# Two token blocks share the first pass over the streamed FFN weights, and the conditioning rows move to other queues

**Trace summary.** One profiled execution on the slowest core, in us unless ns is written; L12 is line 12 of the kernel. 1 busy time (PEld: TensorE's weight loads), 2 busy tenths in 40 slices (PEclk: granted clock), 3 DMA queues, 4 the chain that ended last, 5 costly groups with the idle time before them and its releaser, 6 DMA issues.

```text
span 3198.7 us, 43059 instructions; the slowest of 8 cores (3181.9 to 3198.7 us)
## 1 busy us (share of the span) xinstructions
PE 2906.9 (91%) x13840; PEld 1249.8 (39%) x13840; DVE 1126.5 (35%) x1832; ACT 1546.0 (48%) x2539; POOL 67.5 (2%) x146
## 2 busy tenths in 40 slices
PE   0799999979989989999998998999999999989997
PEld 0344444434434434344343343334334333423343
DVE  1434433334333344344344244225224322521243
ACT  0221422323224354545546655664775677498631
POOL 1000000000000000000000000000000000000000
PEclk9999999989999979999999999999999999999998
DMA  9946329887783354345344335226224322612253
GB/s 208 228 104 178 122 81 197 140 175 163 162 180 92 109 148 120 118 126 179 108 138 148 94 110 169 86 87 197 67 90 149 125 73 65 199 52 68 77 175 112
DMA packets 124533, 417.21 MB, mean 130 GB/s; under 512 B 14688, under 2 KB 20832, under 8 KB 118752
## 3 DMA queue, kind: packets, MB, share of 16 engines
q1 hardware_dynamic: 90432, 300.14, 31.3%
q0 software_dynamic: 13152, 82.86, 13.9%
q10 hardware_dynamic: 20736, 31.47, 3.4%
HBM read 410.75 MB, written 72.37 MB: 151 GB/s over the span
## 4 chain that ended last, share of the span: by engine, by line
PE 80%; DMA 8%; ACT 6%; issue 4%; DVE 2%; ACTq 0%; SPq 0%; DVEq 0%; POOL 0%; POOLq 0%
PE pb L436 17%; PE pb L343 16%; PE pb L361 10%; PE pb L448 9%; PE pb L505 7%; PE pb L483 5%; PE pb L419 5%; DMA ada_late<-ada 4%; PE pb L556 3%; PE pb L396 3%; ACT pt L806 2%; DMA ada_early<-ada 2%; DMA wsl<-sin 2%; PE pb L384 2%; PE pb L330 2%
## 5 line engine op out<-in xcount | busy, mean ns | idle before, releaser
L806 ACT ACTIVATE pt<-pb,biasT 128x512 bf16<-128x512 f32 (+3 forms) x1152 | 686.3, 651 | 314.5 <-PE pb L483 198.7
L436 PE MATMUL pb<-hF,wsl 128*128 128x512 bf16 x2816 | 732.0, 382 | 6.6 <-DVE sg L1079 5.5
L436 PEld LDWEIGHTS pb<-hF,wsl 128*128 128x128 bf16 x2816 | 259.4, 98 | 327.9 <-issue 67.6
L674 ACT ACTIVATE sl<-pb 128x512 bf16<-128x512 f32 x176 | 105.2, 597 | 538.1 <-PE pb L343 514.6
L361 PE MATMUL pb<-actT,wd 128*128 128x512 bf16 x1408 | 318.0, 387 | 42.5 <-DVE actT L961 42.4
L505 PE MATMUL pb<-pt,Vc 128*128 128x512 bf16 (+3 forms) x1152 | 336.9, 370 | 20.9 <-ACT pt L806 14.0
L448 PE MATMUL pb<-actT,wsl 128*128 128x512 bf16 x1408 | 343.7, 379 | 0.3 <-DVE actT L1087 0.3
L343 PE MATMUL pb<-hT,W1g 128*128 128x512 bf16 x1408 | 337.5, 382 | 6.1 <-ACT hT L638 5.8
L1079 DVE SCALAR_TENSOR_TENSOR sg<-th,pb 128x512 bf16<-128x512 f32 x176 | 121.0, 688 | 607.7 <-ACT th L775 538.2
L343 PE MATMUL pb<-hT,W1u 128*128 128x512 bf16 x1408 | 334.4, 380 | 0.0
L483 PE MATMUL pb<-qT,KT 64*128 64x512 bf16 (+3 forms) x1152 | 217.6, 374 | 71.0 <-ACT pt L806 26.4
(11 more groups left out here) (126 smaller groups left out, 2142.0 us busy)
## 6 DMA issues: line engine op xcount, KB each, us to landing
wsl<-sin SPq DMA_DIRECT2D x88, 512.0 KB, 5.5
wsl<-s2g SPq DMA_DIRECT2D x88, 512.0 KB, 3.8
wsl<-s2u SPq DMA_DIRECT2D x88, 512.0 KB, 3.7
ada_late<-ada ACTq DMA_DIRECT2D x96, 256.0 KB, 9.3
wsl<-s2d SPq DMA_DIRECT2D x64, 384.0 KB, 3.1
wd<-s1d SPq DMA_DIRECT2D x56, 384.0 KB, 16.5
wsl<-s2d SPq DMA_DIRECT2D x64, 320.0 KB, 2.9
wd<-s1d SPq DMA_DIRECT2D x56, 320.0 KB, 5.1
```

The source lines that it names most:

```text
L436: mm = e.matmul(ps[:], wv[:, kc, (fc % 2) * 128:(fc % 2 + 1) * 128], hF[:, kc, :], start=(kc == 0), stop=(kc == 7))
L806: e.activation(pt[(2 * s + half) % 6][:, n0:TB], ps[:, n0:TB], AF.Exp, bias=biasT[:, kb, h:h + 1], scale=0.125).then_inc(a_p, 1)
```

**Old kernel.**

| what | value |
|---|---|
| runs (us) | 3207.52, 3219.93, 3350.47; median 3219.93 |
| profiled execution: span of the slowest core | 3198.7 us |
| time that goes with it | 3207.5 us (the run next above that span, by 8.8 us) |
| TensorE busy | 2906.9 us, 91% of the span |
| first FFN | up to 1115.9 us of the span |
| all 8 cores | 3181.9 to 3198.7 us, granted clock 0.975 to 0.979 |

**Task.**

```python
mod = jax.nn.silu(c) @ ada_w + ada_b            # ada_w: 1024 x 9216, float32
(sh1, sc1, g1, sh2, sc2, g2, sh3, sc3, g3) = jnp.split(mod, 9, axis=-1)
h = rmsnorm(x, norm1_g) * (1 + sc1) + sh1
x = x + 0.5 * g1 * ((silu(h @ w_gate1) * (h @ w_up1)) @ w_down1)   # 1024 -> 2816 -> 1024
h = rmsnorm(x, norm2_g) * (1 + sc2) + sh2
x = x + g2 * hybrid_mixer(h)                    # attention heads and conv groups
h = rmsnorm(x, norm3_g) * (1 + sc3) + sh3
x = x + 0.5 * g3 * ((silu(h @ w_gate2) * (h @ w_up2)) @ w_down2)
out = rmsnorm(x, final_g)
```

**Change tried.** Six things are edited.

- Blocks 0 and 1 run as a pair: two column tiles of block 0, the same two of block 1, and so on; block 1 has its own `hT1`, `act1a` and `act1b`. Then the down groups of the first half alternate between the two blocks; those of the second half run block by block. Blocks 2 to 7 run one after the other as before. Block 2's and block 3's norm work moves to the end of the block ahead of them.
- Rows 0 to 47 come in 12 pieces of 1 MB (four rows each), in SyncE's queue: two pieces, `x` of block 0, six pieces, `x` of block 1, four pieces. Some of their slots lie in the space of `W1g` and `W1u`.
- POOL starts `load_w1` only when 20 rows are done; the tenth and fourteenth pieces wait for 32 and 48 rows. The down weights' first half passes through 4 slots in the pair.
- Rows 48 to 79 are used in column tiles 2 to 13 of block 2, rows 80 to 143 over 88 tiles from block 3 on. POOL issues their loads (`load_row`), with 5 slots.
- POOL also takes over the stores of the second norm (`store_h2`) from ScalarE.
- The 54 conversions start with tile 2 of block 2 and are spread over 126 tiles.

The core of the diff (of the three `ffn1_pair`, that of ScalarE stands here):

```diff
+NROW = 5
...
+        ORDER = [(b, fc) for p in range(NFC // 2) for b in range(2) for fc in (2 * p, 2 * p + 1)]
+        ORDER += [(i, fc) for i in range(2, NB) for fc in range(NFC)]
+        fpos = {key: q for q, key in enumerate(ORDER)}
+        DOWN = [(b, 0, dc) for dc in range(8) for b in range(2)]
+        DOWN += [(b, 1, dc) for b in range(2) for dc in range(8)]
...
+        def rows_at(q):
+            if 6 <= q < 14:
+                return range(32 + 2 * (q - 6), 34 + 2 * (q - 6))
+            if 46 <= q < 58:
+                return range(48 + 32 * (q - 46) // 12, 48 + 32 * (q - 45) // 12)
+            if 66 <= q < 154:
+                return range(80 + 64 * (q - 66) // 88, 80 + 64 * (q - 65) // 88)
+            return range(0)
...
             pe.wait_ge(p_const, N_CONST)
+            norm_stats("n1", 0)
             for n in range(4):
                 mod_half(n)
-            norm_stats("n1", 0)
-            for i in range(NB):
+            ffn1_pair()
+            for i in range(2, NB):
                 ffn1(i)
...
+            def ffn1_pair():
+                for p in range(NFC // 2):
+                    for b in range(2):
+                        silu(b, 2 * p)
+                        if p == 0 and b == 0:
+                            for dc in range(8):
+                                square("n1", 1, dc)
+                            rstd("n1", 1)
+                            h1(1)
+                        silu(b, 2 * p + 1)
+                for dc in range(8):
+                    square("n1", 2, dc)
+                rstd("n1", 2)
+                h1(2)
...
-            load_x(0)
             load_ada(0)
             load_ada(1)
+            load_x(0)
+            for c in range(2, 8):
+                load_ada(c)
             load_x(1)
-            load_ada(2)
+            for c in range(8, 12):
+                load_ada(c)
             keep_d1(0)
             keep_d1(1)
-            for i in range(1, NB):
+            for dc in range(10):
+                if dc < 8:
+                    store_x1_part(dc)
+                if dc >= 2:
+                    sp.wait_ge(d_xc[dc - 2], 16)
+                    load_x_part(2, dc - 2)
...
-            for u in range(2, 12):
-                load_w1(u)
-            cast_d1(0)
-            for u in range(12, 22):
-                load_w1(u)
+            gp.wait_ge(v_ada, 20)
+            for u in range(22):
+                if u == 10:
+                    gp.wait_ge(v_ada, 32)
+                if u == 14:
+                    gp.wait_ge(v_ada, 48)
+                load_w1(u)
+                if u == 11:
+                    cast_d1(0)
             cast_d1(1)
-            for c, (name, out_ap, in_ap) in enumerate(todo):
-                t = 3 * NFC + 86 * c // len(todo)
-                gp.wait_ge(pe_done, G.end[("u1", t // NFC, t % NFC)])
-                conv(name, out_ap, in_ap)
...
+            for q in range(44, 176):
+                i, fc = ORDER[q]
+                for k in rows_at(q):
+                    if k + NROW < 144:
+                        load_row(k + NROW)
+                f0 = 17 if i == 2 else 8
+                if f0 <= fc < f0 + 4:
+                    store_h2(i - 1, 2 * (fc - f0))
+                    store_h2(i - 1, 2 * (fc - f0) + 1)
+                while c < len(todo) and 46 + 126 * c // len(todo) <= q:
+                    gp.wait_ge(pe_done, G.end[("u1", i, fc)])
+                    conv(*todo[c])
+                    c += 1
```

More of the change, by code:

```diff
@@ L192, in build_program @@
         pbanks = [st.enter_context(nc.psum_tensor(f"pb{k}", [128, 512], F32)) for k in range(8)]
-        d_w1 = [sem(f"d_w1{k}") for k in range(22)]
+        d_w1 = [sem(f"d_w1{k}") for k in range(11)]
         d_wc1 = [sem(f"d_wc{k}") for k in range(NSLOT1)]
@@ L201, in build_program @@
         d_vecs, d_ccol, d_adab = sem("d_vecs"), sem("d_ccol"), sem("d_adab")
[L202 to L204 removed]
+        d_ada = [sem(f"d_ada{k}") for k in range(12)]
+        d_adg = [sem(f"d_adg{k}") for k in range(NROW)]
+        d_xc = [sem(f"d_xc{k}") for k in range(8)]
         d_x = [sem(f"d_x{k}") for k in range(2)]
@@ L335, in ffn1 @@
                     for fc in range(f0, f0 + nf):
[L336 to L347, removed]
+                        gate_up(i, fc)
+                        if fc == (12 if i == 2 else 5):
                             norm_stats("n2", i - 1)
-                        if fc == 20:
+                        if fc == 20 and i > 2:
                             norm_stats("n1", i + 1)
                     for dc in range(8):
[L352 to L362, removed]
+                        down(i, h, dc)
+                        if i == 2 and h == 1 and dc == 3:
+                            norm_stats("n1", 3)
             def gn_conv(i, n):
@@ L632, in h1 @@
             def h1(i):
-                if i > 0:
-                    act.wait_ge(pe_done, G.end[("u1", i - 1, NFC - 1)])
+                if i > 1:
+                    act.wait_ge(pe_done, G.end[("u1", 0 if i == 2 else i - 1, NFC - 1)])
+                hx = hT1 if i == 1 else hT
                 for dc in range(8):
@@ L661, in h3, with silu @@
                              scale=1.0).then_inc(a_h3, 1)
[L663 to L667, removed]
+            def silu(i, fc):
+                q = fpos[(i, fc)]
+                ps = group(("g1", i, fc))
+                act.wait_ge(v_act, q - 2)
+                e.activation(sl[q % 3][:], ps[:], AF.Silu).then_inc(a_silu, 1)
@@ L669, in ffn1 @@
             def ffn1(i):
+                s0, r0, h0 = (8, 13, 16) if i == 2 else (1, 6, 7)
                 for fc in range(NFC):
[L671 to L678, removed]
@@ L679, in ffn1 @@
-                    if i > 1 and fc == 6:
-                        rstd("n2", i - 1)
[L681 to L687, removed]
+                    silu(i, fc)
+                    if s0 <= fc < s0 + 4:
+                        square("n2", i - 1, 2 * (fc - s0))
+                        square("n2", i - 1, 2 * (fc - s0) + 1)
@@ L688, in ffn1 @@
+                    if fc == r0:
+                        rstd("n2", i - 1)
+                    if h0 <= fc < h0 + 4:
+                        h2(i - 1, 2 * (fc - h0))
+                        h2(i - 1, 2 * (fc - h0) + 1)
+                    if i > 2 and 16 <= fc <= 19:
                         square("n1", i + 1, 2 * fc - 32)
                         square("n1", i + 1, 2 * fc - 31)
+                if i == 2:
+                    for dc in range(8):
+                        square("n1", 3, dc)
```

287 lines of the change are left out of this document (193 added, 94 removed).

**Predicted.** TensorE was taken as the chain for 80% of the span, with winnable waits in the first FFN for conditioning sums and `actT`. Terms -47.6 + 7.6 - 41 = -81 gave 3126.5 or 3139, taken as 3133 us, range 3105 to 3185.

**Outcome.** New time over old: 0.9735, so faster.

The changed kernel takes 3121.32 and 3129.85 us where the kernel before takes 3207.52 to 3226.26: a ratio of **0.9735, with an interval of 0.9687 to 0.9783**. Left out are two more executions of it, 3409 and 3457 us, in which one die of the chip showed a lower granted clock, and one of the kernel before, 3350 us. The profiled execution is that of 3121.32 us; forecast were 3133, from 3105 to 3185.

What follows compares the result with a forecast made beforehand.

Steps and rivals of the forecast that it cites:

- The start, -47.6: Start: rows no longer share the engines with early weight casts; first up group at 62 us instead of 109.6.
- Blocks 0 and 1, +7.6: Blocks 0 and 1: 10 for the pair, 4 into block 2 and 0.6, less 7.0 lost before.
- The part named first: In the pair: block 1's `hT` waits behind ScalarE's squares and is complete at 79 us, +8.4 us.
- one term of +4: Change to block 2: its `x` lands late and its norm follows against three groups, +4 us.
- Block 2, +6 and +2: Block 2: rows and conversions ask for 4.1 us of DMA in 3.45, +6; block 3's norm late, +2.
- what is left of block 1's store and block 2's first down weights: Block 2: 8 us of the 37 that the engines owe in some 33.5 us.
- Blocks 3 to 7, 5 us kept of 54: Blocks 3 to 7: thinner conversions, and rows sharing their queue, leave 5 of the 54 us lost.
- Rival A: Late rows: engines, not the queue, were full; only thinner conversions help, half the 54 us stay, 22 us worse; chance 0.14.
- The sum: Whole kernel: -47.6 + 7.6 - 41 = -81 us; 3126.5 or 3139 by the base, 3133 taken.
- Rival B: Start: late weights replace late rows; first up group at 81 us, 19 us worse, 3152; chance 0.13.
- Rival C: Block 2: rows land in 25.8 us and come 77 us late; 92 us worse, 3225; chance 0.07.

Runs made afterwards that it cites:

- w1_at_once: The changed kernel without POOL's wait for row 20 ahead of the first W1 weights; ratio 0.9784 to the kernel before.
- squares_early: The changed kernel with ScalarE's squares for block 1, and TensorE's mean, ahead of block 0's first groups; ratio 0.9696 to the kernel before.
- conv_after_rows: The changed kernel with the first conversion at tile 14 of block 2 in place of tile 2; ratio 0.9685 to the kernel before.

**Why the prediction was right, and where not.**

On the slowest cores (7 before, 4 after) the first FFN ends 71.6 us earlier; forecast were 81. The span fell by 78.9 us, closer to the forecast than its steps are, and that is luck in part, as the last step shows. By the prediction's steps:

- **The start, -47.6: measured -47.5.** Rows 0 to 31 were done within 2 us of when it said (first norm piece at 54.07, said 52.5), `W1u` came at 58.72 (said 59), the first up group at 62.09 (said 62). The 59 is two misses of some 3 us that cancel: row 20 let the weights go at 39.8 (said 37), and they took 19 us (said 22). The cause given, casts beside the rows, holds, but not alone: w1_at_once leaves ten casts there and has 36 of 49 us. That small packets got rows so little of the engines is not in the prediction.
- **Blocks 0 and 1, +7.6: measured +7.2, and 2.4 in block 2's first gate group.** The stage is 4.9 us longer (245.3 for 240.4), with 2.3 us less work. The part named first was right: block 1's `hT` is complete at 79, as said, behind ScalarE's squares, and squares_early takes it away. At the change to block 2 TensorE waited 2.2 us for the squares of block 2's norm, inside this stage, and the first gate group of block 2 took 2.4 us too long behind `hT`, where one term of +4 stood.
- **Block 2, +6 and +2: the step that failed, by size.** It lost 18.9 us on the slowest core, 0.1 before; without the 2.4 of its first gate group 16.4, where 8 were forecast. The place, the mechanism and the sign were there: more load than the engines can do, and a sum that TensorE meets too early. The norm of block 3 took 3.0 of these us, where +2 stood, so 13.4 stand against +6. The term that was mis-sized is the 8 us for "what is left of block 1's store and block 2's first down weights": SyncE issued that store at 312.37 us, with block 2 begun at 307.41, so all of it was left, and with the eight down weights it took 54.4% of the engines from 310 to 345 us, 19 us. With 19 for 8 the prediction's load is 48 us in 33.5, 11 more, where the loss came out 7.4 more: an estimate of the miss and not a test of it. conv_after_rows puts 11.3 us of the loss on the conversions beside them; no run takes the store and the weights away.
- **Blocks 3 to 7, 5 us kept of 54: measured 3.7 kept of 53.7.** The result is right and the reason was half of it. The prediction let two edits work together. Rival A said that moving rows between queues is worth nothing and that thin conversions alone count: it was right that thin conversions are enough (3.8, where it priced 27), and wrong that the queue is worth nothing (4.8 without them, 20.1 with neither). The slots and the stores of `h2`, which the prediction priced at nothing or only in passing, hold 30 of the 51 us of the table in the order in which they were put back.
- **The sum.** The rest of the span, after the first FFN, went from 2082.8 to 2075.4 us, 7.4 less, where the prediction had 0. Part of it is that other cores are the slowest (the mean over the cores fell by 4.3 us, from 2074.5 to 2070.2); the remainder wasn't tested. It hides most of the 9.4 us missed in the first FFN; the prediction had no step for it.

Rival B did not come: TensorE waited 5.4 us for a weight. Rival C, block 2 strangled, came in its beginnings: rows landed there in 8.3 us, far from the 24 from which it decides.

**What to carry to other kernels.**

Ask of each load at the start what it shares the engines with and how large its packets are beside the other's; the one with small packets gets the smaller share of the engines' time. Where a slow stream is spread over a program, look for the stage that already has a burst (here block 2's rows, beside a store and eight down weights) and leave it out of the spreading. When a stall comes from several loads that each fit, taking any one away may end it, so undoing one edit at a time can show that it is needed for nothing; undo them together before believing that.

**What was not expected of the hardware.**

Two queues with work shared the 16 engines by count of packets (745 to 743, and 698 to 693), not by bytes or time: beside the same casts, rows in 256 KB loads got a quarter of the engines' time, in 1 MB pieces half. And stores of 128 KB in ScalarE's queue, beside full engines, took 43 to 45 us to land, with a row load behind them landing after 37.6, and a single issue took up to 6.9 us.
